# Solving the 16-token systems of a chunked delta rule in two slots of a hand-written round, and its product levels three slots earlier

## The chip, the cores and the metric

One NeuronCore of a Trainium2 chip runs the kernel. The metric is the device time of one execution in microseconds. The core has five engines with an instruction queue each: TensorE (PE in the profile; PEld is its weight load), VectorE (DVE), ScalarE (ACT), GpSimd (POOL) and SyncE (SP), which here issues most DMAs. Each queue runs in order, and engines wait for one another by semaphores.

## The reference, cut to what matters

The kernel computes one layer of an encoder: input normalisation, a mixer of neighbourhood attention and a gated DeltaNet, and a mixture of experts, for 1024 tokens of width 1024 and 16 meta tokens, in float32. The change is in the DeltaNet alone. For each of 8 heads and two directions, chunks of tokens are put through a triangular system:

```python
kb = k * beta[..., None]
m = jnp.where(strict, jnp.einsum('bhnid,bhnjd->bhnij', kb, k) * decay, 0.0)
sol = lax.linalg.triangular_solve(jnp.eye(C) + m, rhs, left_side=True, lower=True, unit_diagonal=True)
...
def step(S, inp):
    v_new = u_c - jnp.einsum('bhcd,bhde->bhce', w_c, S)
    o_c = jnp.einsum('bhcd,bhde->bhce', qd_c, S) + jnp.einsum('bhij,bhje->bhie', a_c, v_new)
    S = S * gl_c[..., None, None] + jnp.einsum('bhcd,bhce->bhde', kd_c, v_new)
    return S, o_c
```

## The kernel before

Three phases follow one another: projections and attention, `deltanet`, and `merge` with the experts. In `deltanet` the kernel uses chunks of 128 tokens (8 tiles of a head, both directions at once), and needs for each tile the inverse of a triangular matrix of 128 x 128. It builds it from the bottom: the 16 x 16 blocks on the diagonal are inverted by substitution, and then three levels of products (BASE = 4 to LAST = 6) join blocks of 16 to 32, 64 and 128.

**The rounds.** Every engine runs a loop `for i in range(ROUNDS): for t in range(TICKS)` with 11 rounds of 24 slots written out by hand. In round i four heads are under way: head i is projected, convolved and normalised (flag a, rounds 0 to 7); head i-1 gets its inverse (flag b, rounds 1 to 8); head i-2 is scanned, one tile in three slots (flag c, rounds 2 to 9); head i-3 is normalised and stored (flag f). So round 1 has no scan beside its inverse, rounds 2 to 7 have everything but the first one's store, and round 8 has no projection beside its inverse except that of the z gate. What an engine does in a slot stands in its own block, and its order within a slot is that of the text: the scan first, the head's other work, and the inverse (`if b:`) last.

**The inverse of a head, slot by slot, as it stands.** Slots 0 to 2: VectorE makes decay arguments (L1438, L1443), TensorE the gram (L1080), VectorE the weighted M (L1458). Slots 3 and 4: SyncE sends the diagonal blocks to DRAM (`send_blocks`, L962, eight DMAs) and fetches them back one system to a partition (`fetch_blocks`, L969, two DMAs); GpSimd makes the first level's masked M (`level`, L1631). Slot 5: GpSimd fills the unit matrices (`unit_of`, L1637, L1639). Slots 6 to 9: VectorE scales the systems (`system_of`, L1467, L1468) and substitutes (`solve_rows`, two instructions for each of 15 rows, L1480 and L1484, each waiting for the one before), then clears a diagonal and turns a copy (`turn_back`, L1489, L1491). Slots 10 and 11: SyncE sends the solution (`send_solved`, L974, L975) and fetches it back tile-wise (`fetch_solved`, L981, eight DMAs). Slot 13: VectorE spreads it to block-diagonal matrices, transposes them and makes the first sides (`spread_blocks`, L1496, L1499, L1505, L1511). Slots 14 to 22: three levels of three slots. In a level's first slot TensorE multiplies both halves (`level_x`, L1104, 8 multiplies a half, each two instructions here), ScalarE copies them with a factor (`copy_x`, L1310) and GpSimd makes the transposed sides (`sides_t`, L1648); in its second and third slot TensorE does one half each (`level_p`, L1118, and L1121 at the last two levels), VectorE updates the inverse (`level_up`, L1518, L1522, L1524, L1511), and GpSimd masks M for the next level.

**The scan of one tile**, three slots: TensorE k times state (L1132), VectorE the residual (L1548); TensorE inverse times residual (L1138), ScalarE two copies (L1324, L1326), VectorE the next tile's beta factor (L1536); TensorE the state's update (L1145) and the output (L1153, L1154), VectorE the new state (L1559) and, in a head's second half, the output's sum (L1566). GpSimd makes masked A and decayed queries (L1665, L1657) ahead of it.

**Beside them** in slots 0 to 17 go the projections (L1032, half a piece a slot, copied by ScalarE at L1209), and VectorE convolves (L1384, L1387 in slots 6 to 8, 12 to 14 and 18 to 20), with tanh on ScalarE (L1226, slots 8, 14, 20), silu on VectorE (L1392, slots 9, 15, 21), square on ScalarE (L1230), square sums on TensorE (L1040, slots 10 and 16) and the normalisation on VectorE (L1396, slots 11 and 17). The z gate's pieces are projected in slots 18 to 21. The 16 meta tokens have a small chain of their own (`meta`, L1060 to L1069).

## Time and profile before

| | us |
|---|---|
| three runs, lowest to highest | 2442.52 to 2447.06 |
| their median | 2445.47 |
| the profiled execution | 2442.55 |
| its span, first to last instruction | 2440.8 |

| engine | busy us (share of the span) | instructions |
|---|---|---|
| TensorE | 2198.1 (90%) | 8320 |
| TensorE weight load | 1313.5 (54%) | 8320 |
| VectorE | 1033.7 (42%) | 2285 |
| ScalarE | 642.7 (26%) | 1569 |
| GpSimd | 594.9 (24%) | 721 |

A share is a mean over three phases with different limits. The delta rule lies between 385 and about 1402 us of the span. In the timelines below a row is one instruction or a run of equal ones; the bracket at its end says how long the engine had been idle before it and which instruction released it. The start times of a round are taken at the first L1438 of VectorE, which belongs to slot 0: 447.46, 541.32, 654.40, 768.93, 883.22, 999.49, 1115.57 and 1231.64 us for rounds 1 to 8.

### The profile page before, as it was taken

Reading aid. Unit: us, or ns where it says so; the run is one execution under the profiler, and the core shown is the slowest. Engines: PE = TensorE matmul, PEld = TensorE weight load, DVE = VectorE, ACT = ScalarE, POOL = GpSimd, SP = SyncE. Lnnn points to the kernel's source line nnn. Section 1 sums busy time; section 2 is a strip of 40 time slices with the busy share of each in tenths; the row PEclk is TensorE's granted clock in tenths of the full one; section 3 lists DMA queues with packets and bytes.
Section 4 is the critical chain, followed back from the end, with each engine's and each line's share of the span. In section 5 each row is a group of like instructions: output and inputs, shape, how many; then the busy total and the mean of one; then the engine's idle time right before and its main releaser. Section 6 shows DMA issues by size and latency. Waiting matters only on the chain. (4 is left out here: it accounts for less than half of the span.)

```text
span 2440.8 us, 24453 instructions
## 1 busy us (share of the span) xinstructions
PE 2198.1 (90%) x8320; PEld 1313.5 (54%) x8320; DVE 1033.7 (42%) x2285; ACT 642.7 (26%) x1569; POOL 594.9 (24%) x721
## 2 busy tenths in 40 slices
PE   5999998779989898999967659999999979999987
PEld 3566665556657665666656424444454544444443
DVE  5444453576676766666664200012112532111116
ACT  3333332333444444344433200000000011111110
POOL 7212400032433333333424110030111211321100
PEclk9999999989999999999979679999999979999999
DMA  7302101101021121111110072220223448988835
GB/s 249 81 10 52 36 27 48 41 25 53 25 62 39 53 64 31 56 31 56 31 40 22 14 267 72 79 95 18 73 95 99 169 155 319 345 322 305 324 139 210
DMA packets 131087, 258.13 MB, mean 106 GB/s; under 512 B 71008, under 2 KB 92832, under 8 KB 117392
## 3 DMA queue, kind: packets, MB, share of 16 engines
q1 hardware_dynamic: 114432, 236.53, 28.3%
q0 software_dynamic: 16528, 20.00, 2.6%
q8 instruction: 69, 1.13, 0.2%
q14 instruction: 58, 0.48, 0.1%
HBM read 236.89 MB, written 38.44 MB: 113 GB/s over the span
## 5 line engine op out<-in xcount | busy, mean ns | idle before, releaser
L1032 PE MATMUL gdn_bank<-hT,w_head 128*128 128x347 f32 (+2 forms) x1408 | 489.4, 494 | 9.9 <-ACT gdn_raw L1209 5.1
L1032 PEld LDWEIGHTS gdn_bank<-hT,w_head 128*128 128x128 f32 x1408 | 263.6, 195 | 165.1 <-issue 63.8
L2339 PE MATMUL tail_bank<-tail_arena 128*128 128x512 f32 x544 | 244.1, 602 | 2.2 <-DVE tail_arena L2075 1.2
L2189 PE MATMUL tail_bank<-hT,tail_arena 128*128 128x512 f32 x512 | 225.0, 598 | 0.0
L446 PE MATMUL front_bank<-hT,front_arena 128*128 128x347 f32 (+5 forms) x512 | 178.5, 494 | 0.0
L2339 PEld LDWEIGHTS tail_bank<-tail_arena 128*128 128x128 f32 x544 | 102.6, 194 | 120.1 <-issue 120.1
L2189 PEld LDWEIGHTS tail_bank<-hT,tail_arena 128*128 128x128 f32 x512 | 97.9, 192 | 121.7 <-issue 121.7
L1932 DVE SCALAR_TENSOR_TENSOR tail_arena<-tail_arena,tail_bank 128x512 f32<-128x512 f32 x32 | 20.6, 683 | 299.7 <-PE tail_bank L2207 299.7
L1657 POOL TENSOR_TENSOR gdn_q_decayed<-gdn_k_q,gdn_decay_tiles 128x128 f32<-128x128 f32 x128 | 76.5, 618 | 284.1 <-ACT gdn_decay_tiles L1315 246.0
L304 POOL DMA_DIRECT2D front_arena<-in_bias x192 | 101.5, 538 | 149.8 <-DVE front_arena L686 147.9
L446 PEld LDWEIGHTS front_bank<-hT,front_arena 128*128 128x128 f32 x512 | 94.4, 193 | 56.7 <-issue 26.0
L2357 PE MATMUL tail_bank<-tail_arena 128*128 128x512 f32 x272 | 122.5, 593 | 1.6 <-ACT tail_arena L2459 1.6
L1648 POOL TENSOR_TENSOR gdn_inverse_T_side<-gdn_inverse_T,con 128x512 f32<-128x512 f32 x48 | 79.3, 1659 | 164.7 <-DVE gdn_inverse_T L1505 57.3
L2081 DVE SCALAR_TENSOR_TENSOR tail_arena<-tail_arena,tail_bank 128x256 f32<-128x256 f32 x34 | 14.3, 421 | 233.1 <-ACT tail_arena L2453 233.1
L2207 PE MATMUL tail_bank<-tail_arena 128*128 128x512 f32 x256 | 112.5, 592 | 0.0
L2231 PE MATMUL tail_bank<-tail_arena 128*128 128x512 f32 x256 | 111.1, 593 | 0.0
L2417 ACT ACTIVATE tail_arena<-tail_bank 128x512 f32<-128x512 f32 x32 | 17.4, 594 | 346.2 <-PE tail_bank L2189 346.2
L2541 POOL DMA_INDIRECT s_y<-tail_arena,tail_y_index x32 | 31.8, 993 | 282.0 <-DVE tail_arena L2089 275.3
L1665 POOL TENSOR_TENSOR gdn_A_T_side<-gdn_A_T,con 128x128 f32<-128x128 f32 x128 | 99.8, 799 | 0.0
L1387 DVE SCALAR_TENSOR_TENSOR gdn_k_q<-gdn_raw,colv,gdn_k_q 128x1040 f32<-128x1040 f32 x64 | 84.5, 1321 | 1.3
L2207 PEld LDWEIGHTS tail_bank<-tail_arena 128*128 128x128 f32 x256 | 48.6, 190 | 61.2 <-issue 61.2
L2506 POOL TENSOR_TENSOR hT<-hT,tail_arena 128x1024 f32<-128x1024 f32 x8 | 19.2, 2403 | 249.6 <-DMA hT<-s_xn 249.6
(352 smaller groups left out, 3543.9 us busy)
## 6 DMA issues: line engine op xcount, KB each, us to landing
tail_arena<-in_w_gate_up SPq DMA_DIRECT2D x34, 2048.0 KB, 8.5
tail_arena<-in_w_down SPq DMA_DIRECT2D x34, 1024.0 KB, 11.8
w_head<-in_w_gdn SPq DMA_DIRECT2D x32, 512.0 KB, 4.0
tail_arena<-in_w_merge SPq DMA_DIRECT2D x16, 1024.0 KB, 5.0
tail_arena<-in_w_merge SPq DMA_DIRECT2D x16, 768.0 KB, 4.5
gdn_decay_rows<-s_rows SPq DMA_DIRECT2D x8, 1024.0 KB, 7.2
gdn_decay_tiles<-s_rows SPq DMA_DIRECT2D x128, 64.0 KB, 3.4
tail_arena<-s_y SPq DMA_DIRECT2D x8, 1024.0 KB, 11.9
```

The lines of the kernel that those rows point to most:

```text
L304: eng.dma_start(dst, src).then_inc(bias_in[half][p % 2], 16)
L446: ins = pe.matmul(bank[6 + e % 2][:, 0:n], w[:, p % 2, c, m, :], hT[:, c, a:a + n], start=(c == 0), stop=(c == DC - 1))
L1032: ins = pe.matmul(abank(n)[:, 0:hi - lo], w[:, ld % 2, c, :], hT[:, c, lo:hi], start=(c == 0), stop=(c == DC - 1))
L1387: v.scalar_tensor_tensor(dst, src[:, j:j + L], taps[:, j:j + 1], dst, ALU.mult, ALU.add).then_inc(conv, 1)
L1648: g.tensor_tensor(et[:, bs, :], ft[:, h % 2, bs, :], four(side(k)), ALU.mult).then_inc(et_d, 1)
L1657: g.tensor_tensor(qd[:, n % 2, d, :], kq[:, h % 3, 1, tok(tile_of(d, s))], rt[:, n % 3, d, :], ALU.mult).then_inc(qd_d, 1)
L1665: g.tensor_tensor(at[:, n % 2, d, :], atc[:, h % 2, tile_of(d, s), :], incl[:, d, :], ALU.mult).then_inc(at_d, 1)
L2189: ins = pe.matmul(bank[q][:, :], w_gate[:, DC * q + c, :], hT[:, c, META + HALF * k:META + HALF * k + HALF], start=(c == 0), stop=(c == DC ...
L2207: ins = pe.matmul(bank[3][:, :], w_branch[:, NPAIR + c, :], og[k][:, c, :], start=(c == 0), stop=(c == GH - 1))
L2231: ins = pe.matmul(bank[MIX[t][f]][:, :], merged[k][:, c, P * (t % 4):P * (t % 4) + P], wo[:, c, HALF * f:HALF * f + HALF], start=(c == 0), ...
L2339: ins = pe.matmul(bank[2 + b % 2][:, :], xT[:, b % 2, c, :], w_up[b % RING][:, c, :], start=(c == 0), stop=(c == DC - 1))
L2357: ins = pe.matmul(bank[5 + f2][:, :], hidT[:, b % 2, f, :], w_dn[b % RING][:, f, HALF * f2:HALF * f2 + HALF], start=(f == 0), stop=(f == F ...
```

## The change

The levels' first slot becomes 11 in place of 14 (`level_of`, read by TensorE, ScalarE, VectorE and GpSimd). On VectorE the systems are scaled and rows 0 to 7 substituted at the end of slot 5, rows 8 to 14 and the copy back at the end of slot 6; slots 7, 8 and 9 have no part of the solve any more, and `spread_blocks` stands at the end of slot 10. On SyncE the send and the fetch of the solution stand in slots 7 and 8, so ahead of the decay tiles of slot 9, behind which they stood. On GpSimd `unit_of` stands in slot 3 ahead of `level`. No instruction is added or removed.

```diff
--- before.py
+++ after.py
@@ -905,7 +905,7 @@
         tok = lambda t: slice(META + P * t, META + P * (t + 1))
         real = lambda t: slice(P * t, P * (t + 1))
         batch = lambda b: slice(NI * b, NI * (b + 1))
-        level_of = lambda t: ((t - 14) // 3 + BASE, (t - 14) % 3) if 14 <= t < 14 + 3 * (LEVELS - BASE) else (0, 0)
+        level_of = lambda t: ((t - 11) // 3 + BASE, (t - 11) % 3) if 11 <= t < 11 + 3 * (LEVELS - BASE) else (0, 0)
 
         w_in = [sem(f"w_head_in{k}") for k in range(2)]
         a_done, a_read = sem("piece_done"), sem("piece_copied")
@@ -992,9 +992,9 @@
                         send_blocks(i - 1)
                     if b and t == 4:
                         fetch_blocks(i - 1)
-                    if b and t == 10:
+                    if b and t == 7:
                         send_solved(i - 1)
-                    if b and t == 11:
+                    if b and t == 8:
                         fetch_solved(i - 1)
                     if f and t == 4:
                         h = i - 3
@@ -1607,13 +1607,13 @@
                             args(i - 1, 1)
                         elif t in (1, 2):
                             weighed(i - 1, t - 1)
-                        elif 6 <= t < 10:
-                            if t == 6:
-                                system_of(i - 1)
-                            solve_rows(i - 1, 4 * (t - 6), min(4 * (t - 6) + 4, EDGE - 1))
-                            if t == 9:
-                                turn_back(i - 1)
-                        elif t == 13:
+                        elif t == 5:
+                            system_of(i - 1)
+                            solve_rows(i - 1, 0, 8)
+                        elif t == 6:
+                            solve_rows(i - 1, 8, EDGE - 1)
+                            turn_back(i - 1)
+                        elif t == 10:
                             spread_blocks(i - 1)
                         elif k and at_level:
                             level_up(i - 1, k, at_level - 1)
@@ -1678,9 +1678,9 @@
                         h = i - 1
                         k, at_level = level_of(t)
                         if t in (3, 4):
+                            if t == 3:
+                                unit_of(h)
                             level(h, BASE, t - 3)
-                        elif t == 5:
-                            unit_of(h)
                         elif k and at_level == 0:
                             sides_t(h, k, 0)
                             sides_t(h, k, 1)
```

## Rows read from the trace of the kernel before

**Rows 1.** Busy time by stretch: stretch, us, PE, PEld, DVE, ACT, POOL busy (count), PEclk, DMA.

```profile
447.46:541.32 93.86, 71.93 (x295) 49.78 (x296) 61.62 (x116) 31.93 (x70) 25.38 (x28) 0.87 0.14 37
...
654.40:768.93 114.53, 105.56 (x518) 74.24 (x517) 77.20 (x171) 50.69 (x117) 42.03 (x50) 0.99 0.16 46
...
883.22:999.49 116.27, 107.26 (x519) 75.21 (x518) 77.22 (x170) 50.68 (x117) 42.05 (x50) 0.97 0.16 45
...
1231.64:1319.00 87.36, 65.33 (x339) 51.60 (x340) 50.26 (x141) 29.89 (x89) 31.31 (x42) 0.82 0.11 25
```

**Rows 2.** TensorE timeline, a middle round: start us, us, instruction, count, idle before.

```profile
691.63 0.71 PE L1132 MATMUL gdn_bank<-gdn_state,gdn_k_q 128*128 128x128 f32 x4 [2.32 <-DVE gdn_state L1559]
...
697.84 3.93 PE L1040 MATMUL gdn_bank<-gdn_raw,con 128*128 128x347 f32 x6 [1.41 <-ACT gdn_raw L1230]
...
724.11 1.16 PE L1118 MATMUL gdn_bank<-gdn_decays_X,gdn_inverse_T_side 128*128 128x128 f32 x8 [0.83 <-ACT gdn_decays_X L1310]
```

**Rows 3.** VectorE timeline, the same round.

```profile
679.66 0.61 DVE L1548 SCALAR_TENSOR_TENSOR gdn_residual<-gdn_bank,tab,gdn_v_T 128x128 f32<-128x128 f32 x2 [3.06 <-PE gdn_bank L1132]
...
690.98 0.60 DVE L1559 SCALAR_TENSOR_TENSOR gdn_state<-gdn_state,tab,gdn_bank 128x128 f32<-128x128 f32 x2
...
695.26 1.42 DVE L1392 SCALAR_TENSOR_TENSOR gdn_k_q<-gdn_tanh,gdn_k_q 128x1040 f32<-128x1040 f32 x1
```

**Rows 4.** Busy time by stretch, VectorE alone: the four stretches of the solve.

```profile
683.01:685.98 2.97, 2.56 (x12) 1.00 0.73 257
689.05:690.98 1.93, 1.69 (x10) 1.00 0.00 0
692.71:694.74 2.03, 1.79 (x9) 1.00 0.00 0
696.60:698.65 2.05, 1.74 (x10) 0.81 0.00 0
```

**Rows 5.** SyncE's DMA issues of that round, and landing of L969's line.

```profile
676.24 1.11 SPq L969 DMA_DIRECT2D gdn_inverse_side<-s_y  x2
...
701.23 4.64 SPq L981 DMA_DIRECT2D gdn_inverse_side<-s_y  x8
...
DMA to landing us min/median/max: 2.0/2.3/2.6
```

**Rows 6.** Groups by line, 400 to 1320 us: busy, mean ns, idle before.

```profile
L1387 DVE SCALAR_TENSOR_TENSOR gdn_k_q<-gdn_raw,colv,gdn_k_q 128x1040 f32<-128x1040 f32 x64 | 84.5, 1321 | 1.3
...
L1524 DVE TENSOR_TENSOR gdn_inverse_T<-gdn_inverse_T,gdn_bank 128x512 f32<-128x512 f32 x32 | 21.9, 684 | 26.6 <-PE gdn_bank L1121 26.6
```

**Rows 7.** Line L1467 (ns least, median, most), and GpSimd timeline of the middle round.

```profile
L1467 DVE TENSOR_TENSOR gdn_inverse_side<-gdn_inverse_side,tabx x8: 409/668/684, 469.0 to 1258.1; 64x256 f32<-64x256 f32 x8
...
680.88 2.52 POOL L1665 TENSOR_TENSOR gdn_A_T_side<-gdn_A_T,con 128x128 f32<-128x128 f32 x2
...
761.18 0.87 POOL L1665 TENSOR_TENSOR gdn_A_T_side<-gdn_A_T,con 128x128 f32<-128x128 f32 x2
```

**Rows 8.** TensorE, then VectorE timeline of the first round with a solve.

```profile
518.05 1.95 PE L1104 MATMUL gdn_bank<-gdn_inverse_side,gdn_M_level_T 128*128 128x128 f32 x16
...
531.42 2.05 PE L1104 MATMUL gdn_bank<-gdn_inverse_side,gdn_M_level_T 128*128 128x128 f32 x8 [4.23 <-DVE gdn_inverse_side L1511]
...
544.57 0.61 PE L1138 MATMUL gdn_bank<-gdn_residual,gdn_inverse_T_beta 128*128 128x128 f32 x4
...
466.43 0.22 DVE L1426 TENSOR_TENSOR gdn_meta_inverse<-gdn_meta_inverse,gdn_meta_P 64x64 f32<-64x64 f32 x1 [10.55 <-ACT gdn_meta_P L1277]
...
534.67 1.24 DVE L1392 SCALAR_TENSOR_TENSOR gdn_v<-gdn_tanh,gdn_v 128x1040 f32<-128x1040 f32 x1 [1.14 <-ACT gdn_tanh L1226]
```

**Rows 9.** VectorE, then TensorE timeline of the last round with a solve.

```profile
1282.44 0.59 DVE L1559 SCALAR_TENSOR_TENSOR gdn_state<-gdn_state,tab,gdn_bank 128x128 f32<-128x128 f32 x2
...
1293.48 0.61 PE L1132 MATMUL gdn_bank<-gdn_state,gdn_k_q 128*128 128x128 f32 x4
...
1320.13 0.68 PE L1132 MATMUL gdn_bank<-gdn_first_state,gdn_k_q 128*128 128x128 f32 x4
```

## The prediction

> **What bounds the kernel now.** I began with the page. Its chain that ended last is no help here: it starts in the merge phase, behind the stretch that the change touches. Its slices show TensorE at nine tenths in most of the delta rule, so the question is what TensorE waits for there. I cut that stretch by the eight rounds that solve small systems, from one round's first L1438 (slot 0) to the next [rows 1]: the first such round takes 93.9 us, with TensorE busy for 71.9 of them; of the six after it two are shown, 114.5 us with 105.6 busy and 116.3 with 107.3; the last takes 87.4, busy for 65.3. So the first and the last are chains of waits, and the six between are TensorE's own work with a few holes in it. TensorE's timeline of one of the six [rows 2] shows the holes. The largest are at slots 9 and 10: L1132 waits 2.32 us for VectorE's state, and the square sums of L1040 wait 1.41 us for ScalarE, which itself waits for VectorE's silu. VectorE's timeline of the same slots [rows 3] says why: its residual of slot 6 starts at 679.66 after 3.06 us of idleness, and from there it has no gap of note until the solve's copy back ends at 698.65 [rows 4]. VectorE is behind in slots 6 to 9, and TensorE's order makes everybody wait for it. That is where the change puts the same work into another order.
>
> **The change in the six middle rounds.** The solve is 30 row operations, two to scale the system, one memset and one copy, in four stretches of 2.97, 1.93, 2.03 and 2.05 us [rows 4]. None goes away: 8.98 us of VectorE are moved, and so are the send of two DMAs, the fetch of eight, and the spread.
> Slot 5 now holds the first 2.97 + 1.93 us. They can't use all the idleness ahead of 679.66, because they wait for the blocks: the second fetch of L969 is issued half a microsecond after 676.24, its landing takes 2.3 us [rows 5], so the data is there at 679.1. The solve's first part then runs from 679.1 to 684.0, and the residual queued behind it starts at 684.0, not at 679.66: 4.3 us late.
> From that residual to the state of slot 8 are 690.98 - 679.66 = 11.3 us now. In the new order the stretch loses 2.97 + 1.93 and gains 2.03 + 2.05, so it takes 10.5: the state starts at 694.5, which is 3.5 us late, and L1132 of slot 9 is as late. Only then does the new order pay: the 2.03 us between state and silu are gone. The silu would start at 694.5 + 4.28 - 2.03 = 696.7, but ScalarE's tanh must first see the convolution of slot 8 (an L1387 of 1.3 us [rows 6] behind the state, with 1.1 of tanh after it), so I take 697.5 against 695.26: 2.2 us late. The square sums, the products and the normalisation are late by as much.
> The rest of the round gets the levels three slots earlier. Spread_blocks moves from slot 13 to slot 10, where it waits for the fetched solution: L981's eight fetches start at 701.23, 2.6 us behind the copy back's end, and the last of them is issued at about 705.4 [rows 5] and lands some 2.2 us later, 9.0 us in all after the copy back. The copy back now ends at 691.7, so the solution is there at 700.7. VectorE gets to it at about 701: nothing is lost, and there is nothing to spare. Everything queued behind that wait on VectorE (the state of slot 11, the normalisation, the convolution of slot 12), and TensorE behind the state, is late at once if the transfers are. SyncE meets only the tiles of slot 9 behind the earlier waits; they are used at slot 12. GpSimd's unit_of moves ahead of the first level, 0.4 us of fills while it waits for VectorE anyway.
> The 80 multiplies of levels 4 and 5 and the first of 6 are only moved. Of the stalls in that stretch the 0.83 us at L1118 [rows 2] grows, since VectorE now has a convolution between two level updates, while a shorter wait ahead of the second batch of L1104 (its sides come late now) goes; together I take -0.2 us, bounds -1.5 and +1.5. At the end of the round a batch of level 6 now fills the time between slot 22's L1138 and slot 23's L1145; that filler goes, but it was done earlier, so it moves no sum.
> VectorE and GpSimd slow one another: L1467 takes 409 ns at best and 684 ns at worst, and the pair of L1665 takes 2.52 us beside VectorE against 0.87 elsewhere [rows 7]. The solve's first part now runs beside these GpSimd operations. I take +0.4 us (one and a half times the 0.27 us that L1467 loses), bounds 0 and 1.7. The Trainium skill, "SBUF — State Buffer", section "Who interferes with whom", has a sharper rule: a VectorE instruction with two SBUF inputs and a GpSimd instruction that reads SBUF exclude each other for a whole instruction. By it the two GpSimd pairs of that stretch could hold the solve for twice 0.87 us; the row shows 0.27 lost by one instruction, and I keep to the row.
> Sum of a middle round: 2.2 - 0.2 + 0.4 = 2.4 us later, six times: **+14.4 us**.
> The clock comes on top. A middle round at a granted clock of 0.99 takes 114.5 us and one at 0.97 takes 116.3 [rows 1]: 1.7 us. Both levels occur now, with the half clock coming after the holes of slots 9 and 10. These holes become longer (3.5 us more at slot 9), so I expect three rounds to go to the lower share: **+5.2 us**, bounds 0 and six times 3.4.
>
> **The first round** (no scan) gains. VectorE idles for 10.55 us ahead of slot 6 there [rows 8], so the solve's first part is free. Its levels now run among the projections of slots 11 to 17. Before, the last ones had nothing beside them: L1104 waits 4.23 us for VectorE and runs at half clock (8 multiplies in 2.05 us, where 16 take 1.95 at 518.05), and the next round's L1138 comes at 544.57, 26.5 us after slot 17's L1104 [rows 8]. What is left at the end of the round is the v chain alone. TensorE's last projection ends some 1 to 2 us later than its 518.05 of now (48 more multiplies ahead of it, 5.3 us, which is three times the 1.95 of 16 less the drain of each, and fewer waits in levels 4 and 5), so the evacuation is at 520.0. Five convolution steps of 1.32 take 6.6 at most, two level updates of 0.68 [rows 6] 1.4, tanh 1.1, silu 1.2: silu ends at 530.3, against 534.67 + 1.24 = 535.9. The last two level updates, which stand behind that silu now, are by then done; beta and residual add 1.2 (twice the residual's 0.61), and L1138 comes at 531.5: **-13.0 us**, bounds -16 and -6 (silu's own 5.9 us is the least).
>
> **The last round** (no projections). Its solve also starts when the blocks land, the copy back ends about a microsecond earlier, and so the levels start no more than a microsecond earlier. But spread_blocks now stands ahead of the state of slot 11, where it stood behind that of slot 11 and the residual of slot 12. VectorE comes out of it at about 1281.5, with the state of slot 11 to do; now it comes out at 1282.44 with that of slot 14 [rows 9]. One scan step has gone behind the wait. The second batch of level 5 then starts near 1292.5, as now, but the order stands at slot 15 and not at 18 (1293.48). From there it is 26.65 us to the next round's 1320.13; three slots more hold the multiplies of levels 5 and 6 that lie behind this point now (5.3 us) and a scan step, five groups of four multiplies at half a microsecond each (0.61 with the drain) and a small one of the meta tokens, 2.8: 8.1 us; and the wait at the end 0.7: 26.65 - 5.3 + 8.1 + 0.7 = 30.15, **+3.5 us**, bounds 0 and 8.
>
> **Sum:** -13.0 + 14.4 + 5.2 + 3.5 = +10.1 us on the profiled 2442.55 us (span 2440.8). The median of the runs is 2445.47, 2.9 above it; I add 10 to the median: **2455.5 us**.
>
> **Rivals.**
> *Faster.* The middle rounds give their loss back inside the round: levels done by slot 19 leave VectorE free while TensorE works through the z pieces, and the waits around 724 vanish. With +0.3 a round the sum is -13.0 + 1.8 + 3.5 = -7.7, so 2437.8 us. It decides once a middle round loses less than 0.8 us. For it: the first round's tail, plainly empty. Against it: VectorE has no idleness to take from in slots 6 to 9.
> *No change.* +1.6 a round, the clock as before: -13.0 + 9.6 + 3.5 = 0, 2445.6 us.
> *The clock.* The longer holes take the half clock into slots 8 to 10 in all six rounds, 3.4 us each: -13.0 + 14.4 + 20.4 + 3.5 = +25, 2471 us. For it: the granted clock is 1.00 ahead of the present holes and 0.81 behind them, in the last stretch of [rows 4].
> *The exclusion rule holds in full*: 1.7 in place of 0.4 us a round, +7.8, 2463 us.
> That the change doesn't bring the levels forward (a late solution) is in the bounds: each microsecond that spread_blocks waits at slot 10 costs up to six.
>
> **How the numbers follow.** My forecast 0.45, faster 0.17, no change 0.17, the clock 0.13, exclusion 0.08. A measurement of this kernel can tell about 0.2%, 4.9 us, from no change. Slower by more: 0.66; within: 0.17; faster by more: 0.17. The likeliest case's own range is 2450 to 2461; with the others the range is 2439 to 2470.
>
> **What would show it.** Right: in a middle round L1467 some 2.5 us behind the end of slot 5's state, a wait of some 2.5 us at slot 7's L1138 and of near 4 at slot 9's L1132, the round 2 to 4 us longer; the first round near 85 us by L1438, with the rest of its gain in the next round's first slots; the last near 91. Wrong: middle rounds of unchanged length, blocks that land ahead of slot 5's state, VectorE idle for a long time before L1496 in a middle round, or a first round that keeps its tail.

## The result, and the profile after

The change makes the kernel faster by 0.24%: 2438.28 us median against 2445.61, ratio 0.9976 with an interval of 0.9965 to 0.9987. In a second measurement (e0_whole) it was 0.9984 [0.9974, 0.9994]. The forecast was 2455.5 us, so its sign was wrong. The time lies near that of the rival called Faster (2437.8), which had given the middle rounds a loss of 0.3 us each. One execution of the kernel before, in the session of e8 to e11, took 8454 us and stays out of the ratios.

The profiled execution of after took 2441.24 us (span 2439.5), 1.3 us less than the one of before. So the account by rounds below is one of 1.3 us, not of the 6 us that the ratio gives: after's profiled execution was among its three slowest of eight, before's close to its fastest run. TensorE is busy for 2195.2 us, VectorE for 1032.3. Cut by rounds at VectorE's first L1438 as in [rows 1] (stretch, us, busy time and count of PE, PEld, DVE, ACT, POOL, granted clock, DMA share, GB/s), after reads:

```profile
446.49:533.94 87.45, 71.92 (x308) 49.53 (x308) 60.33 (x116) 32.16 (x70) 22.34 (x24) 0.92 0.15 40
533.94:646.68 112.74, 104.55 (x506) 74.45 (x507) 75.73 (x168) 45.57 (x112) 41.15 (x57) 0.96 0.16 42
646.68:762.25 115.57, 103.93 (x518) 73.51 (x517) 77.16 (x170) 50.59 (x117) 40.84 (x51) 1.00 0.16 46
762.25:877.54 115.29, 105.56 (x517) 74.28 (x516) 77.27 (x171) 50.45 (x117) 40.91 (x51) 0.99 0.17 46
877.54:993.33 115.79, 105.78 (x519) 74.60 (x518) 77.29 (x170) 50.58 (x117) 40.84 (x51) 0.99 0.16 46
...
1226.70:1315.79 89.09, 63.76 (x339) 50.15 (x340) 49.33 (x141) 29.87 (x89) 31.82 (x42) 0.83 0.10 25
```

Round 1 is 6.4 us shorter and round 8 is 1.7 longer, as signs go what was expected. Round 3 is 1.0 longer at a clock of 1.00 where it had 0.99; round 5 is 0.5 shorter at 0.99 where it had 0.97. That is the first sight of what went wrong: round 3 did get longer waits, and the clock did not fall.

Cut at the first L1138 of each round (slot 1, the point for which the prediction gave 531.5 us in round 2), the two profiled executions differ so:

| stretch | before | after | difference | forecast |
|---|---|---|---|---|
| start of the delta rule to slot 1 of round 2 | 159.47 | 149.71 | -9.8 | -13.0 |
| round 2 | 111.23 | 113.91 | +2.7 | +2.4 |
| rounds 3 to 7 | 576.06 | 578.85 | +2.8 | +12.0, and the clock +5.2 |
| round 8 | 91.67 | 93.39 | +1.7 | +3.5 |
| rounds 9 and 10, to the merge phase | 107.22 | 109.33 | +2.1 | 0 |
| all the rest | 1395.15 | 1394.31 | -0.8 | 0 |

The sum is -1.3 us. Rounds 9 and 10 hold no instruction of the change; over all kernels of this study whose round 9 is untouched they take 100 to 109 us by how much half clock falls into them (52 to 85 us of it; half clock is TensorE at 1.2 GHz in place of 2.4), so those 2.1 us are not counted to the change.

TensorE's timeline of after in round 3, which starts at 646.68 (start us, us, instruction, count, idle before):

```profile
677.75 0.68 PE L1138 MATMUL gdn_bank<-gdn_residual,gdn_inverse_T_beta 128*128 128x128 f32 x4 [3.06 <-DVE gdn_residual L1548]
...
687.58 0.71 PE L1132 MATMUL gdn_bank<-gdn_state,gdn_k_q 128*128 128x128 f32 x4 [2.69 <-DVE gdn_state L1559]
...
692.28 1.73 PE L1040 MATMUL gdn_bank<-gdn_raw,con 128*128 128x347 f32 x4 [0.94 <-ACT gdn_raw L1230]
...
720.83 0.49 PE L1118 MATMUL gdn_bank<-gdn_decays_X,gdn_inverse_T_side 128*128 128x128 f32 x2 [0.69 <-ACT gdn_decays_X L1310]
...
757.60 0.57 PE L1145 MATMUL gdn_bank<-gdn_v_new_to_end,gdn_k_T 128*128 128x128 f32 x3 [1.12 <-ACT gdn_v_new L1326]
```

Against [rows 2]: slot 7 has a wait of 3.06 us that was not there, slot 9 has 2.69 in place of 2.32, slot 10's first square sums 0.94 in place of 1.41, L1118 0.69 in place of 0.83, and slot 23's L1145 waits 1.12 where it waited 0.19. VectorE in the same round, and of round 4 L1467 and two row operations:

```profile
671.62 0.42 DVE L1467 TENSOR_TENSOR gdn_inverse_side<-gdn_inverse_side,tabx 64x256 f32<-64x256 f32 x1 [2.74 <-DMA gdn_inverse_side<-s_y]
...
677.00 0.60 DVE L1548 SCALAR_TENSOR_TENSOR gdn_residual<-gdn_bank,tab,gdn_v_T 128x128 f32<-128x128 f32 x2
...
686.93 0.60 DVE L1559 SCALAR_TENSOR_TENSOR gdn_state<-gdn_state,tab,gdn_bank 128x128 f32<-128x128 f32 x2
...
689.88 1.24 DVE L1392 SCALAR_TENSOR_TENSOR gdn_k_q<-gdn_tanh,gdn_k_q 128x1040 f32<-128x1040 f32 x1 [0.61 <-ACT gdn_tanh L1226]
...
785.36 0.42 DVE L1467 TENSOR_TENSOR gdn_inverse_side<-gdn_inverse_side,tabx 64x256 f32<-64x256 f32 x1 [0.85 <-DMA gdn_inverse_side<-s_y]
...
789.41 0.38 DVE L1484 TENSOR_TENSOR gdn_inverse_side<-gdn_inverse_side 128x60 f32<-128x60 f32 x1
789.82 0.23 DVE L1480 TENSOR_TENSOR gdn_inverse_side<-gdn_inverse_side 128x63 f32<-128x63 f32 x1
```

The solve does wait for its blocks: 2.74 us in round 3, 0.85 in round 4. Counted from the round's start, the state of slot 8 is 3.7 us later than in [rows 3] (686.93 - 646.68 against 690.98 - 654.40) and the silu 2.3.

### The profile page after: what moved, and what is told of

It reads as the page before. It is cut to its first block and busy times, and to the rows that moved or that the text cites. A ratio compares the mean times of both kernels' runs of the same rounds, so it can differ in the third digit from the quotient of the medians.

```text
span 2439.5 us, 24453 instructions
## 1 busy us (share of the span) xinstructions
PE 2195.2 (90%) x8320; PEld 1312.9 (54%) x8320; DVE 1032.3 (42%) x2285; ACT 642.5 (26%) x1569; POOL 586.2 (24%) x721
## 5 line engine op out<-in xcount | busy, mean ns | idle before, releaser
L1657 POOL TENSOR_TENSOR gdn_q_decayed<-gdn_k_q,gdn_decay_tiles 128x128 f32<-128x128 f32 x128 | 81.5, 658 | 364.0 <-ACT gdn_decay_tiles L1315 314.8
L2339 PEld LDWEIGHTS tail_bank<-tail_arena 128*128 128x128 f32 x544 | 102.6, 194 | 120.1 <-issue 120.1
L1665 POOL TENSOR_TENSOR gdn_A_T_side<-gdn_A_T,con 128x128 f32<-128x128 f32 x128 | 85.7, 690 | 0.0
L2207 PEld LDWEIGHTS tail_bank<-tail_arena 128*128 128x128 f32 x256 | 48.6, 190 | 61.2 <-issue 61.2
L2231 PEld LDWEIGHTS tail_bank<-tail_arena 128*128 128x128 f32 x256 | 48.3, 190 | 58.8 <-issue 58.8
```

Of the source, the lines that this page charges most:

```text
L1657: g.tensor_tensor(qd[:, n % 2, d, :], kq[:, h % 3, 1, tok(tile_of(d, s))], rt[:, n % 3, d, :], ALU.mult).then_inc(qd_d, 1)
L1665: g.tensor_tensor(at[:, n % 2, d, :], atc[:, h % 2, tile_of(d, s), :], incl[:, d, :], ALU.mult).then_inc(at_d, 1)
L2207: ins = pe.matmul(bank[3][:, :], w_branch[:, NPAIR + c, :], og[k][:, c, :], start=(c == 0), stop=(c == GH - 1))
L2231: ins = pe.matmul(bank[MIX[t][f]][:, :], merged[k][:, c, P * (t % 4):P * (t % 4) + P], wo[:, c, HALF * f:HALF * f + HALF], start=(c == 0), ...
L2339: ins = pe.matmul(bank[2 + b % 2][:, :], xT[:, b % 2, c, :], w_up[b % RING][:, c, :], start=(c == 0), stop=(c == DC - 1))
```

## The experiments

**Which rounds pay.** Theory A: the empty tail of the first round is the gain. Rival B: less half clock in the middle rounds is. Four kernels, with EARLY as the rounds in which the solve stands in the new slots and AHEAD as those in which the levels do (cut; e0_whole is after itself, and the other three stand against before):

```diff
-                        elif t == 5:
+                        elif i in EARLY and t == 5:
                             system_of(i - 1)
 ...
+        first = lambda i: 11 if i in AHEAD else 14
 ...
+        EARLY, AHEAD = (1,), (1,)                                    # e1_first_only
+        EARLY, AHEAD = (2, 3, 4, 5, 6, 7), (2, 3, 4, 5, 6, 7)        # e2_middle_only
+        EARLY, AHEAD = (8,), (8,)                                    # e3_last_only
```

e0_whole: 

> The whole change once more, beside its three parts. Theory A (the first round's empty tail is the gain, the middle rounds about break even): 7 us faster than before in the median (0.997). Rival B (the gain comes from less half clock in the middle rounds): the same total. What tells them apart is the sum of the parts: A expects first-only + middle-only + last-only to add up to it, within 3 us, with the first round's part at -8 or more.

e1_first_only: 

> The new slots in round 1 alone (the inverse of head 0), the old ones in rounds 2 to 8. Theory A: 9 to 12 us faster than before, more than the whole change gives, about 0.996. Rival B: 4 to 6 us faster, less than the whole change. By the sum on record the first round alone is worth -13.

e2_middle_only: 

> The new slots in rounds 2 to 7 alone. Theory A: 0 to 4 us slower (0.4 us a round in the two profiles at hand, half clock included). Rival B: 4 us or more faster. The sum on record: 14 to 20 us slower.

e3_last_only: 

> The new slots in round 8 alone. Theory A and the sum on record: 2 to 4 us slower, since spread_blocks stands ahead of a scan step that it waited behind. Rival: 0, the level chain starts no earlier and the scan step hides in it.

Measured against 2444.73 us of before: the whole 2439.49 (0.9984 [0.9974, 0.9994]), the first round alone 2437.35 (0.9976 [0.9963, 0.9989]), the middle alone 2441.69 (0.9996 [0.9986, 1.0006]), the last alone 2449.17 (1.0024 [1.0013, 1.0035]); by the ratios -4, -6, -1 and +6 us. The signs are nearly as theory A said, the sizes are not: the first round gave about half to two thirds of what A asked and fits B, the last cost more than A said, and the middle rounds neither lose what A allowed nor gain what B asked. In the traces the kernels with the new round 1 reach slot 1 of round 2, counted from the start of the delta rule, by 8 to 10 us earlier and give 1.9 to 2.8 of them back in round 2. Rounds 3 to 7 take 575.8 us in e2_middle_only, with 10.2 us of half clock (summed over the trace's clock record), and 579.1 with 34.1 in both kernels that keep the old middle rounds. Before itself, with the same order there, took 576.1 with 27.3: one order differs by 3 us from one profiled execution to another. So both theories hold a part: the gain is the first round's, and the middle rounds of e2 break even because of the clock.

**The solve without the levels.** The solve, its send and its fetch moved, the levels left at slot 14:

```diff
+        EARLY, AHEAD = (1, 2, 3, 4, 5, 6, 7, 8), ()
```

> The solve, the send and the fetch of the solution stand in the new slots in every round; the product levels stay at slot 14 and the spread at slot 13. Theory A (two terms of the middle rounds are separate: the moved solve costs waits in slots 7 to 9, about 1.6 us a round, and gives back half clock, about 1.4 a round, since the waits of slots 9 and 10 no longer stand together; the levels' move is what shortens the first round and lengthens the last): five middle rounds within 4 us of before, half clock in them 10 to 20 us where before had 27, first round not shorter by more than 2 us, last round not longer by more than 1: the whole 0 to +4 us. Rival B (the levels' move is what changes the half clock, the solve alone only costs): half clock unchanged, five middle rounds +6 to +10, the whole +6 to +12 us.

2452.69 us, 1.0030 [1.0015, 1.0046]; rounds 3 to 7 take 587.0 us with 34.1 us of half clock, 11 more than before. Theory A falls: moving the solve did not lower the half clock, which leaves the levels' move as a part of what lowered it in the whole change. A round of e4_solve_only, and the first stretch behind its slot 10:

```profile
654.48:773.86 119.38, 108.75 (x518) 76.20 (x517) 77.61 (x170) 50.58 (x117) 40.68 (x51) 0.96 0.16 44
...
702.15:708.95 6.80, 6.15 (x12) 3.75 (x13) 0.00 (x0) 3.93 (x6) 0.00 (x0) 0.50 0.01 2
```

TensorE is busy for 6.15 of these 6.80 us, at half clock all along. Half clock that falls onto such a stretch costs: from slot 10's square sums on this round takes 73.80 us, where the same order at full clock takes 70.75 (e11_solve_fill below).

**All but the last round**, and the same with one transfer moved:

```diff
+        EARLY, AHEAD = (1, 2, 3, 4, 5, 6, 7), (1, 2, 3, 4, 5, 6, 7)        # both
 ...
+                    if c and t == 4 and ...:                 # e6: the tiles of slot 3, behind fetch_blocks
+                        decay_tiles((i - 2) * TT + 3)
-                    if c and t % 3 == 0 and ...:
+                    if c and t % 3 == 0 and t != 3 and ...:
```

e5_not_last: 

> The change in rounds 1 to 7, the order of before in round 8. Theory A (the last round loses by itself what it loses in the whole change, 2.6 us, and e3_last_only showed up to 5.9): 2 to 6 us faster than the whole change, so -6 to -10 us against the kernel before, round 8 back at about 90.5 us. Rival B (round 8's loss comes from its own half clock, which falls differently after seven new rounds, or what it gains is given back in round 9): within 1.5 us of the whole change.

e6_not_last_tiles: 

> As e5_not_last, and the decay tiles that SyncE issues in slot 3 ahead of the fetch of the blocks are issued behind that fetch, in slot 4. Theory A (the wait of slot 7's L1138, 0.35 us in one round and 1.2 to 3.2 in the others, is the landing of the blocks, which are late by the SyncE issues and transfers ahead of them): the blocks land 0.5 to 2 us earlier behind L1438, the wait at slot 7 falls to about 1 us in the late rounds, and the whole is 3 to 6 us faster than e5_not_last. Rival B (the landing is late by the send's own eight transfers, not by what stands ahead): landing and time as in e5_not_last, within 1.5 us.

e5_not_last: 2437.26 us, 0.9971 [0.9960, 0.9982]; round 8 is back at 90.42 us, as theory A said. As a whole the kernel gains 7 us by its ratio, within A's range; against the whole change that is 1 to 3 us, and the intervals overlap, so the total alone would not tell A from B. e6_not_last_tiles: 2448.02, 1.0017 [1.0004, 1.0030]; the blocks land where they did (24.6 us behind the round's start against 24.5), so these tiles are not what makes the blocks late, and moving them does harm. TensorE of e6 in its round 3:

```profile
675.92 0.68 PE L1142 MATMUL gdn_bank<-gdn_residual,gdn_inverse_T_beta 128*128 128x128 f32 x4 [2.15 <-DVE gdn_residual L1552]
...
689.04 1.22 PE L1136 MATMUL gdn_bank<-gdn_state,gdn_k_q 128*128 128x128 f32 x4 [5.46 <-DVE gdn_state L1563]
```

ScalarE ahead of that wait of 5.46 us, and VectorE:

```profile
677.78 0.42 ACT L1319 ACTIVATE gdn_decay_tiles<-gdn_decay_tiles 128x256 f32<-128x256 f32 x1 [6.74 <-DMA gdn_decay_tiles<-s_rows]
```

```profile
678.33 0.47 DVE L1430 TENSOR_TENSOR gdn_meta_inverse<-gdn_meta_inverse,gdn_meta_P 64x64 f32<-64x64 f32 x1 [2.55 <-ACT gdn_meta_P L1281]
```

ScalarE stands 6.74 us at the exponent of the late tile; the meta tokens' copy is queued behind it, and VectorE, with half of the solve still to do, stands 2.55 us for that copy. A transfer moved by a slot came out as a wait two engines further on.

**The clock by itself.** The old order, with multiplies that nobody reads put into TensorE's two largest waits of a middle round:

```diff
+            def fill(h, n):
+                if n:
+                    pe.wait_ge(kt_in, 2 * h + 1)
+                for _ in range(n):
+                    pe.matmul(quad(BX[0])[:, 0, :], C("ident"), C("ident"), start=True, stop=True, skip_group_check=True)
 ...
+                    if a and c:
+                        fill(i - 1, {9: 8}.get(t, 0))
                     if c:
                         scan(i - 2, t // 3, t % 3)
 ...
+                    if a and c and t == 10:
+                        fill(i - 1, 5)
                     if a and t in (10, 16):
                         square_sums(i, int(t == 16))
```

> The kernel before, with 13 multiplies of 128 x 128 that nobody reads added to TensorE in each of rounds 2 to 7: eight ahead of slot 9's scan multiply, where it waits 2.3 us, and five ahead of slot 10's square sums, where it waits 1.4. At 0.22 us each they fill 2.9 of these 3.7 us. Theory A (the half clock of the middle rounds, 27 us in five of them, follows these holes, and costs 0.45 us per us): half clock in rounds 3 to 7 down to 0 to 10 us and 6 to 14 us faster than the kernel before. Rival B (half clock follows something else, the holes of other slots or the whole round's share): half clock unchanged, time the same or up to 5 us slower, as the added multiplies push the waits behind them.

2437.12 us, 0.9963 [0.9951, 0.9975]: 8.6 us faster than before, by added work alone. In the profiled execution rounds 3 to 7 have no half clock at all and take 570.35 us in place of 576.06. Theory A holds for this kernel; e8_first_fill below, with the same multiplies, did not always stay at full clock. TensorE of e7 in round 5 (884.49 to 998.94); L1046 is the filler:

```profile
919.48 1.95 PE L1046 MATMUL gdn_bank<-con 128*128 128x128 f32 x16
921.96 0.71 PE L1138 MATMUL gdn_bank<-gdn_state,gdn_k_q 128*128 128x128 f32 x4 [0.53 <-DVE gdn_state L1569]
...
926.69 1.38 PE L1046 MATMUL gdn_bank<-con 128*128 128x128 f32 x10
928.17 1.73 PE L1040 MATMUL gdn_bank<-gdn_raw,con 128*128 128x347 f32 x4
```

The waits for VectorE and ScalarE end when they did; only their emptiness is gone. That gives a ruler for the middle rounds. Cut in two at the first square sums of slot 10, round 5 of before:

```profile
883.22:926.89 43.67, 38.25 (x185) 27.14 (x184) 30.43 (x90) 18.46 (x43) 12.21 (x16) 1.00 0.22 62
926.89:999.49 72.60, 69.01 (x334) 48.06 (x335) 46.79 (x81) 32.22 (x75) 29.84 (x34) 0.96 0.13 35
...
926.60:933.40 6.80, 6.45 (x11) 3.45 (x12) 1.98 (x10) 5.68 (x11) 0.00 (x0) 0.50 0.17 29
```

of e7_fill_old:

```profile
884.49:928.17 43.68, 41.36 (x212) 30.27 (x210) 30.43 (x90) 18.48 (x43) 12.22 (x16) 1.00 0.21 62
928.17:998.94 70.77, 66.18 (x334) 46.52 (x335) 46.82 (x81) 32.16 (x75) 29.85 (x34) 1.00 0.14 36
```

and of after:

```profile
877.54:921.67 44.13, 38.25 (x186) 27.13 (x184) 31.91 (x95) 18.48 (x43) 9.85 (x14) 1.00 0.23 66
921.67:993.33 71.66, 67.53 (x334) 47.47 (x335) 45.37 (x75) 32.10 (x75) 30.98 (x37) 0.98 0.12 33
...
646.68:692.28 45.60, 38.09 (x185) 27.00 (x183) 31.80 (x95) 18.48 (x43) 9.87 (x14) 1.00 0.22 64
692.28:762.25 69.97, 65.84 (x334) 46.52 (x335) 45.36 (x75) 32.10 (x75) 30.97 (x37) 1.00 0.12 34
```

The first half is the same with and without the filler. The second is 70.77 us at full clock in the old order and 69.97 in the new one; the 6.5 us of half clock behind the holes of slots 9 and 10 make the old one 72.60, 1.8 more.

**Both orders without half clock.** The fillers put into the first-round variant, into the whole change (sizes for its own waits), and into e4_solve_only; and, in one of them, into the scan's waits of round 9:

```diff
+                        fill(i - 1, {9: 8}.get(t, 0))          # e8, e10: as in e7; new slots in round 1 alone
+                        fill(i - 1, {7: 5, 9: 10}.get(t, 0))   # e9, e11, e14; and 3 ahead of slot 10's square sums
+                    if i == 9:                                 # e10, e14; in the text ahead of the two lines above
+                        pe.wait_ge(ft_up, 8 * GH)
+                        fill(0, (0, 3, 4)[t % 3])
```

e8_first_fill: 

> The new slots in round 1 alone, the order of before in rounds 2 to 8, and the 13 added multiplies a round of e7_fill_old in rounds 2 to 7 (their result is read by nobody). Theory A (the first round's gain and the middle rounds' half clock are independent, and the old order of the middle rounds is the better one once no half clock is left): the 8.6 us of the added multiplies and the 6 to 7 of the first round add up, -13 to -17 us against the kernel before, rounds 3 to 7 at 114.3 us each with no half clock. Rival B (the gains overlap, since the first round shifts where the half clock falls): -7 to -10 us.

e9_new_fill: 

> The whole change with 18 multiplies that nobody reads added in each of rounds 2 to 7: five ahead of slot 7's scan multiply, ten ahead of slot 9's, three ahead of slot 10's square sums (0.22 us each, into waits of 0.4 to 3.2, 2.7 and 0.8 to 0.9 us). Half clock in rounds 3 to 7 near 0, as in e7_fill_old. Theory A (the change loses 1 to 1.6 us of waits in a middle round, which less half clock hid in the plain comparison): rounds 3 to 7 at 115.0 to 115.8 us each against 114.3 of e7_fill_old, so 4 to 8 us slower in these five, and the whole within 4 us of e7_fill_old, the first round's gain being eaten up. Rival B (the middle rounds' waits cost nothing, the new order is as good): rounds 3 to 7 within 2 us of e7_fill_old's, and the whole 4 to 8 us faster than e7_fill_old.

e10_first_fill_tail: 

> As e8_first_fill, and in round 9 (nothing but the scan, some 54 us of half clock between 1334 and 1409 us in e7_fill_old) three added multiplies ahead of the scan's second multiply and four ahead of its third, in waits of 0.8 and 1.1 us. Theory A (half clock follows the waits of TensorE also where the round is a chain): half clock of the tail falls to below 30 us and the scan's chain, where each step has some 2 us of TensorE, gets shorter, 5 to 12 us faster than e8_first_fill. Rival B (the chain there is VectorE's and ScalarE's, or the added multiplies delay the chain by as much as the clock gives): within 2 us of e8_first_fill or slower.

e11_solve_fill: 

> e4_solve_only (solve moved, levels and spread where they were before) with the 18 added multiplies of e9_new_fill. It tells what the levels' move is worth by itself when no half clock is left. Theory A (the levels' move is worth 0.2 to 0.8 us a round by its stalls, and the rest of the 11 us that separate e4_solve_only from e5_not_last in rounds 3 to 7 is half clock): rounds 3 to 7 at 0 to 4 us in sum above e9_new_fill's, and half clock below 7 us in them. Rival B (the late levels cost waits of their own): rounds 3 to 7 in sum 6 us or more above e9_new_fill's with as little half clock.

e14_new_fill_tail: 

> The change in rounds 1 to 7, the old order in round 8, with the added multiplies of e9_new_fill in rounds 2 to 7 and of e10_first_fill_tail in round 9. It stands against e10_first_fill_tail, which differs by the old order in rounds 2 to 7 alone, both with hardly any half clock there. Theory A (without half clock the new order of a middle round is 0 to 1.6 us longer, by the blocks that land late, 0.5 in the mean): 1 to 6 us slower than e10_first_fill_tail, 2423 to 2428 us. Rival B (the new order's earlier levels make up for it): the same or faster.

| kernel | median | ratio to before | rounds 3 to 7 | half clock in them |
|---|---|---|---|---|
| e8_first_fill | 2430.49 | 0.9937 [0.9917, 0.9958] | 578.1 | 17.1 |
| e9_new_fill | 2432.47 | 0.9950 [0.9932, 0.9967] | 573.1 | 3.4 |
| e10_first_fill_tail | 2421.75 | 0.9906 [0.9888, 0.9924] | 570.2 | 0 |
| e11_solve_fill | 2440.37 | 0.9991 [0.9975, 1.0007] | 576.8 | 3.4 |
| e14_new_fill_tail | 2419.91 | 0.9910 [0.9892, 0.9928] | 572.1 | 0 |

The gains of e8 add up as theory A said (-14.1 us), but its runs lie between 2423.9 and 2438.3, and its profiled execution, the slowest of them, still had 17.1 us of half clock in rounds 3 to 7. None of it lies behind slots 9 and 10, where the multiplies were added; all of it begins 74 to 75 us into a round, about slot 16, where TensorE has waits of 0.83, 0.68 and 1.01 us. e7 and e10 have the same rounds 3 to 7 and the same waits, and no half clock there. e9 falls between its two expectations: rounds 3 to 7 are 2.8 us above e7_fill_old's, and the whole gains 12.1 us against before where e7 gained 8.6, with intervals that overlap. e11 is 3.7 above e9 in those rounds with as little half clock: the levels' move is worth 0.7 us a round by itself, at the upper end of theory A. The profiled executions of e9 and e11 were the fastest of theirs, so their rounds are read here and not their totals. e10 and e14 have no half clock in rounds 3 to 7, and differ there by the order and the multiplies that go with it. Five rounds of e14:

```profile
643.23:757.36 114.13, 108.14 (x554) 77.92 (x553) 77.29 (x171) 50.59 (x117) 40.84 (x51) 1.00 0.16 46
757.36:872.75 115.39, 108.07 (x553) 77.77 (x552) 77.47 (x171) 50.58 (x117) 40.85 (x51) 1.00 0.16 46
872.75:986.65 113.90, 108.31 (x555) 78.06 (x554) 77.14 (x170) 50.58 (x117) 40.86 (x51) 1.00 0.16 46
986.65:1102.34 115.69, 108.16 (x554) 77.93 (x553) 77.19 (x170) 50.57 (x117) 40.91 (x51) 1.00 0.16 46
1102.34:1216.52 114.18, 107.36 (x552) 77.41 (x550) 77.35 (x170) 50.58 (x117) 40.71 (x50) 1.00 0.16 46
```

A new round takes 113.9 to 115.7 us where an old one of e10 takes 114.2 to 114.4: 0.4 us more in the mean (572.1 against 570.2 over five). Two of the five rounds carry that, those in which the blocks land late. Cut at slot 10's first square sums as above, rounds 3 to 7 (here from L1438 to L1438) add up to:

| kernel | first halves | second halves | half clock in first, in second |
|---|---|---|---|
| before | 217.6 | 359.6 | 4.5, 22.8 |
| e7_fill_old | 217.7 | 353.9 | 0, 0 |
| e10_first_fill_tail | 217.6 | 353.8 | 0, 0 |
| e4_solve_only | 223.6 | 364.6 | 10.2, 23.8 |
| after | 227.1 | 353.0 | 10.2, 6.8 |
| e14_new_fill_tail | 223.4 | 349.9 | 0, 0 |

So without half clock the new order loses 5.8 us in the five first halves and gains 3.9 in the second ones. The first halves of e14 go by the landing: 43.9 to 44.2 us where the blocks land 23.3 to 23.4 us behind the round's start, 45.4 and 45.7 where they land at 24.5 and 25.0, against 43.5 in the old order. The added multiplies do not lengthen them: round 5 of e2_middle_only has no half clock either and takes 43.9 without them, with the blocks at 23.2.

As a whole e14 is no slower than e10, as rival B said, though its middle rounds lose what theory A allowed: it has that back in round 2, 111.78 us without half clock against 113.98 with 5.5.

e10 is 8.7 us faster than e8, as its theory A asked, though much of the half clock stays. Behind the head's first tile of round 9, a step of the scan takes 6.8 us at half clock in e7 (1337.89 to 1344.71 between two of its scan multiplies) and 4.7 in e10:

```profile
1328.21 0.68 PE L1140 MATMUL gdn_bank<-gdn_state,gdn_k_q 128*128 128x128 f32 x4
1328.72 0.83 PE L1048 MATMUL gdn_bank<-con 128*128 128x128 f32 x6
1329.68 0.68 PE L1146 MATMUL gdn_bank<-gdn_residual,gdn_inverse_T_beta 128*128 128x128 f32 x4
1330.20 1.06 PE L1048 MATMUL gdn_bank<-con 128*128 128x128 f32 x8
1331.44 0.68 PE L1153 MATMUL gdn_bank<-gdn_v_new_to_end,gdn_k_T 128*128 128x128 f32 x4 [0.19 <-ACT gdn_v_new L1341]
...
1332.92 0.68 PE L1140 MATMUL gdn_bank<-gdn_state,gdn_k_q 128*128 128x128 f32 x4
```

Rounds 9 and 10 take 101 us in e10 and e14, against 107 to 109 in before, after, e7 and e8. But e4, e9 and e11 had 100 to 101 there without the multiplies in round 9, in executions with 52 to 55 us of half clock, so part of this can be the luck of one execution; that e10's runs all lie within 5 us speaks for a lasting part. e10 and e14 beat both kernels, by 23 and 24 us against before and by about 16 and 18 against after; between the two no difference can be told.

**Graded, or chance?** The solve moved, the levels at slot 12 or 13:

```diff
+        first = lambda i: 12        # e12_levels_12; 13 in e13_levels_13; spread_blocks a slot ahead
```

e12_levels_12: 

> The solve in the new slots in every round, the levels at slot 12 (spread at slot 11), between the change (11) and e4_solve_only (14). Open is why the half clock of rounds 3 to 7 is 7 to 17 us with the levels at 11 and 34 with them at 14. Theory A (it is graded: each slot that the levels come earlier takes holes out of the stretch behind slot 9): half clock 15 to 25 us, rounds 3 to 7 in sum 581 to 584 us, the whole 0 to +4 us. Rival B (where half clock falls is chance of where the holes lie in time, which every shift throws anew): half clock and time not in order of the slot: slot 12 or slot 13 is as good as 11 or as bad as 14.

e13_levels_13: 

> The same with the levels at slot 13 (spread at slot 12). Theory A (graded): half clock 20 to 30 us, rounds 3 to 7 in sum 583 to 586 us, the whole +2 to +6 us, slower than e12_levels_12. Rival B (chance): out of that order, for example within 2 us of the change or slower than e4_solve_only.

2480.74 us (1.0144 [1.0122, 1.0167]) and 2468.05 (1.0099 [1.0081, 1.0116]): worse than both ends, which neither theory had. Rounds 3 to 7 take 609.6 and 600.1 us with 51.2 and 47.8 of half clock. TensorE of e12 at slot 16:

```profile
738.22 0.85 PE L1042 MATMUL gdn_bank<-gdn_raw,con 128*128 128x347 f32 x2 [1.35 <-ACT gdn_raw L1232]
741.41 1.53 PE L1042 MATMUL gdn_bank<-gdn_raw,con 128*128 128x347 f32 x2 [2.34 <-ACT gdn_meta_v_new L1284]
```

A level and a step of the scan both last three slots; at 11 and 14 a level begins in the same third of the step, at 12 and 13 in another. Before, slot 16's square sums waited 0.68, 0.28 and 1.01 us; here 1.35 and 2.34, for ScalarE's copies. I read this as the levels getting into the way of the convolution and the scan, which the rows suggest and no run isolates. These two kernels so changed more than the place of the holes, and the question that they were built for stays open.

## Why the prediction was wrong, point by point

**The step that failed is the sum of a middle round, +2.4 us times six.** Without half clock a new middle round was 0.4 us longer than an old one (e14 against e10): 1.2 in its first half, where 2.6 were put, and -0.8 in its second, where -0.2 was. The clock, forecast at 5.2 us, came to about 0.4 over five rounds. With 0.4 a round in place of 2.4 the forecast's own sum comes to -1.9 us; so this step turned the sign, and the clock made the miss larger.

**In the round that was worked out, the waits came as forecast.** In round 3 the blocks end the wait of L1467, L1138 of slot 7 waits 3.06 us (some 2.5 forecast), slot 9's L1132 comes 3.7 us later in the round (3.5), the silu 2.3 (2.2), the square sums 2.2 (2.2). Two details missed: slot 9's wait is 2.69 and not near 4, since TensorE itself comes there 3 us later; and GpSimd took 0.5 us from the solve's first part (5.38 against 4.90, 0.4 forecast) but the second part was 0.3 shorter than its parts had been (3.78 against 4.08). The Trainium skill, "SBUF — State Buffer", section "Who interferes with whom", has a VectorE instruction with two SBUF inputs and a GpSimd instruction that reads SBUF exclude each other. The row operations that met one in round 4 took up to 0.38 us, and larger ones a moment later 0.23: each lost some 0.15 us, where a GpSimd instruction there took some 0.44 (two in 0.87). So the trace doesn't bear out the rule in full: the first part lost 0.5 us, where the rival that had it hold in full took 1.7.

**The first half was not right for the mean.** The first halves of rounds 3 to 7 are longer by 2.2, 1.8, 0.5, 2.3 and 2.7 us, 1.9 in the mean against the 2.6 (2.2 and 0.4) that were put on every round. In rounds 3 and 6 the blocks land 24.9 and 25.1 us behind the round's start, in rounds 4 and 5 at 23.1 and 23.3. The prediction had worked out one late round and multiplied by six, though the landing differs as much in before: 24.7, 23.1, 23.3, 25.2 and 24.2 us in its rounds 3 to 7. What differs is the send of the diagonal blocks: in after its eight transfers have landed 4.7 us behind the first issue in rounds 4 and 5 and 6.6 in rounds 3 and 6, and why isn't shown. The landing is not all of it. Round 4 loses 1.8 us with early blocks, because 3.4 us of half clock begin 40.2 us into it, at slot 9's projection. TensorE, in after, round 3 at full clock and round 4:

```profile
688.13 2.50 PE L1032 MATMUL gdn_bank<-hT,w_head 128*128 128x347 f32 x8
...
801.86 4.19 PE L1032 MATMUL gdn_bank<-hT,w_head 128*128 128x347 f32 x8
```

ScalarE copies that projection and then makes the squares that slot 10 waits for. Rounds 4 and 7 of after, e0, e2 and e5 all have half clock at this place, and their first halves are about 1.5 us longer than the landing accounts for (an estimate: round 4 of after 45.3 us, round 5 of e2 43.9, blocks at 23.1 and 23.2). So of the 9.4 us in after's five first halves about 3 are half clock and 6.4 are waits, 1.3 a round.

**The second half was mis-sized: -0.8 in place of -0.2.** At full clock it takes 70.77 and 69.97 us. The stall of L1104 is gone, as forecast; L1118's wait fell from 0.83 to 0.69 us where it was to grow; the 0.68 us ahead of slot 16's first square sums vanished; slot 23 takes 0.9 back.

**The clock cost nothing more, where +5.2 was forecast.** In rounds 3 to 7 half clock fell from 27.3 to 17.1 us, but not its cost. In the second halves it costs 5.7 us before (359.6 less five times 70.77) and 3.1 after (353.0 less five times 69.97); in the first halves it costs nothing before (43.54 us in round 4, which has 3.4 us of it, and 43.50 in e7, which has none) and about 3 after. That is 5.7 against about 6.1. The reasoning was that longer holes at slot 9 bring more half clock. But that hole only grew from 2.32 to 2.69 us, since TensorE had already waited at slot 7, and the change took the holes apart: in the round of [rows 2] waits of 2.32, 0.81 and 1.41 us ended within 6.2 us of one another (691.63 to 697.84), and in after 3.06 and 2.69 end ten apart. That this is why there is less half clock isn't shown. e4_solve_only, with nearly the same waits in the first halves, has 34.1 us: 13.6 of them begin 75 to 77 us into a round, about slot 16, where the four kernels with the plain change there have 3.4 or none; the other 20.4 lie behind slots 7 and 10, where these four have 0 to 6.8. At slot 16 the levels' move took away one of three waits. But e7 and e10 have all three and no half clock, and e8, with the same rounds, has 17.1; so the waits alone don't decide it.

Together, for rounds 3 to 7: about +6.4 for the waits of the first halves, -4.0 for the second, +0.4 for the clock, +2.8 measured; forecast were +13.0, -1.0 and, over six rounds, +5.2.

The rival called Faster thus named the time in part by luck. Its +0.3 for a middle round is near the 0.4 without half clock, and levels done early do give time back in the second half. But it took the first round at 13 and round 2 at 0.3 like the others, where 10 were gained and 2.7 lost again. Of the waits around 724 that it had vanish, the 0.68 us at slot 16 did; the 0.83 and 1.01 stayed at 0.69 and 1.01.

**The first round: -9.8 in place of -13.0, and 2.7 given back in round 2.** From after's first round, TensorE and VectorE:

```profile
508.15 0.49 PE L1118 MATMUL gdn_bank<-gdn_decays_X,gdn_inverse_T_side 128*128 128x128 f32 x2 [2.07 <-ACT gdn_decays_X L1310]
...
519.23 2.49 PE L1032 MATMUL gdn_bank<-hT,w_head 128*128 128x346 f32 x8
...
534.17 1.19 PE L1138 MATMUL gdn_bank<-gdn_residual,gdn_inverse_T_beta 128*128 128x128 f32 x4 [3.55 <-DVE gdn_residual L1548]
```

```profile
531.74 1.24 DVE L1392 SCALAR_TENSOR_TENSOR gdn_v<-gdn_tanh,gdn_v 128x1040 f32<-128x1040 f32 x1 [1.14 <-ACT gdn_tanh L1226]
```

The structure is the forecast one: only the v chain is left at the end ([rows 8] for the levels that stood there). But the last projection ends at 521.7 and not at 519 to 520, by a new wait of 2.07 us at L1118 and half clock behind it, and the silu is 2.7 us late with it (3.3 counted from the start of the delta rule, which is 0.6 earlier in after). The loss in round 2 wasn't forecast in this place, and that it is near the +2.4 of a middle round is luck: with the old first round (e2_middle_only) a new round 2 takes 111.17 us, as long as before's 111.23. The loss arises between slot 1 and slot 3, whose L1132 comes 11.5 us behind slot 1's L1138 where it came 8.8 behind. Some 0.8 us of it are half clock: behind the new hole of 3.55 us L1138 takes 1.19 us in place of 0.61, where half clock had fallen into the empty tail. The other 1.9 stay in e8, e9 and e14, which have no half clock there (10.7 us); in these TensorE waits 1.6 us at slot 2's L1145 for ScalarE, which was held up by VectorE's decay arguments.

**The last round: +1.7 here, +2.7 between the means of four old and three new rounds, against +3.5.** TensorE of after:

```profile
1257.17 1.20 PE L1138 MATMUL gdn_bank<-gdn_residual,gdn_inverse_T_beta 128*128 128x128 f32 x4 [6.37 <-DVE gdn_residual L1548]
...
1273.00 2.26 PE L1104 MATMUL gdn_bank<-gdn_inverse_side,gdn_M_level_T 128*128 128x128 f32 x9 [4.32 <-issue]
```

The levels come no earlier than their solution, for which VectorE's L1496 waits 2.62 us, and a scan step has gone behind it, as worked out with [rows 9]. Which part of the change costs isn't settled: with the solve moved and the levels not, e11_solve_fill has 89.1 us there, as e7_fill_old has (both with 23.9 us of half clock), but e4_solve_only 93.0 (with 34.1).

## What to carry to other kernels

A forecast from one round must be checked against the others before it is multiplied: the one quantity that set the new wait, the landing of a small transfer, differed by 2 us from round to round. Count half clock as a term of its own and ask where it falls, not only how much there is: onto a busy stretch 6.5 us of it cost 1.8, and 3.4 us behind slot 9 cost nothing in the old order and about 1.5 in the new one. Where TensorE is nine tenths busy, multiplies that nobody reads in its short waits were worth at least as much here (8.6 us) as moving the work that caused the waits (4 to 7).

## What the runs showed of the hardware

In before, waits of 2.3, 0.8 and 1.0 to 1.4 us in a stretch where TensorE is otherwise busy are followed by 3.4 to 6.8 us at 1.2 GHz in each of rounds 2 to 7. With two of the three filled, in e7, e8 and e10, none is left behind them. The Trainium skill, "TensorE: Matmul & The Clock Gate", section "Why this matters for your kernels", warns of idle gaps between bursts of matmuls, behind which TensorE falls back to the lower clock; the trace agrees, here already for a wait of 2.3 us (in rounds 2 and 4 of before the half clock begins 1 us behind it and ahead of the shorter ones). The same page, section "What's actually happening", says that the point at which the clock switches is not tied to the kernel's start; here e8 and e10, which have the same rounds 3 to 7, show 17.1 and 0 us of half clock in them, and the runs of e8 had a mean clock of 0.953 to 0.960 and lay 14 us apart.
